# Low parts of the weights on two engines: VectorE makes those of a unit's first half, GpSimd those of the second

## The edit

The second half of every unit gets its `w_lo` from GpSimd, with a semaphore of its own. GpSimd's program is written out stage by stage, so that its small loads stand between the subtractions. The fourth group of channels of the convolution goes to VectorE.

```diff
-        hi_ready, lo_ready, w_used = sem("hi_ready"), sem("lo_ready"), sem("w_used")
+        hi_ready, lo0_ready, lo1_ready, w_used = sem("hi_ready"), sem("lo0_ready"), sem("lo1_ready"), sem("w_used")
...
         def half_is_split(u, h):
 
-            nc.tensor.wait_ge(lo_ready, u.value(2, 2 * RING + 1 + h))
+            place = u + h // 2
+            nc.tensor.wait_ge(lo1_ready if h % 2 else lo0_ready, place.value(1, RING + 1))
...
         def split_lo(u, h):
 
-            nc.vector.wait_ge(hi_ready, u.value(2, 1 + h))
-            nc.vector.tensor_tensor(half_of(w_lo, u, h), half_of(w_raw, u, h), half_of(w_hi, u, h).bitcast(F32),
-                                    ALU.subtract).then_inc(lo_ready, 1)
+            if h % 2 == 0:
+                nc.vector.wait_ge(hi_ready, u.value(2, 1 + h))
+                nc.vector.tensor_tensor(half_of(w_lo, u, h), half_of(w_raw, u, h), half_of(w_hi, u, h).bitcast(F32),
+                                        ALU.subtract).then_inc(lo0_ready, 1)
+
+        def pool_split(u):
+
+            nc.gpsimd.wait_ge(hi_ready, u.value(2, 2))
+            nc.gpsimd.tensor_tensor(half_of(w_lo, u, 1), half_of(w_raw, u, 1), half_of(w_hi, u, 1).bitcast(F32),
+                                    ALU.subtract).then_inc(lo1_ready, 1)
...
                 for h in range(2):
-                    sp.wait_ge(lo_ready, u.value(2, 1 + h))
+                    sp.wait_ge(lo1_ready if h else lo0_ready, u.value(1, 1))
                     fence(sp)
...
+            def three_units(u, n):
+
+                with pool.Fori(0, n) as j:
+                    for b in range(3):
+                        pool_split(At(u.const + b, *u.terms, (j, 3)))
...
+                with pool.Fori(0, R) as r:
+                    three_units(in_round(l, done + r)["u"] + 2, U_ROUND // 3)
...
-                            y_ = conv_y[:, 3, :]
-                            for k in range(TAPS):
-                                src = conv_in[:, 3, k:k + TT * P]
...
-                                    for tt in range(TT):
-                                        pool.tensor_scalar(conv_tmp[tt], src[:, tt * P:(tt + 1) * P], taps[:, 3, k:k + 1], None, ALU.mult)
...
                     for k in range(a, b):
                         dve.drain()
-                        for ch in range(3):
+                        for ch in range(4):
                             src = conv_in[:, ch, k:k + TT * P]
```

More of the change, by code:

```diff
@@ L486, in build @@
         merged2 = proj[:, :, 512:512 + DM]
-        conv_tmp = (w_ukv[:, :], w_router[:, :, :].rearrange("p a b -> p (a b)"))
         ATTN2 = (0, 1536, 2048)
@@ L858, in gate_up @@
                         for h in range(4):
-                            sp.wait_ge(lo_ready, u.value(2, 1 + h))
+                            sp.wait_ge(lo1_ready if h % 2 else lo0_ready, (u + h // 2).value(1, 1))
                             fence(sp)
@@ L896, in _ @@
                 for h in range(AHEAD):
-                    sp.wait_ge(lo_ready, end.value(2, 1 + h))
+                    sp.wait_ge(lo1_ready if h % 2 else lo0_ready, (end + h // 2).value(1, 1))
                     sp.sem_inc(landed[half_slot(end, h)], 32)
@@ L915, in _ @@
             pool.wait_ge(credits, 3)
-            with pool.Fori(0, DEPTH) as l:
+            def three_units(u, n):
+                with pool.Fori(0, n) as j:
+                    for b in range(3):
+                        pool_split(At(u.const + b, *u.terms, (j, 3)))
+            rho = pool.alloc_register("rounds_done_pool")
+            pool.reg_mov(rho, 0)
+            for l in range(DEPTH):
+                done = pool.snap(rho, min_val=0, max_val=4)
+                u = layer1(l, done)["u"]
+                if l == 0:
+                    pool_split(u)
+                    pool_split(u + 1)
                 pool.wait_ge(x_ready, 2 * l + 1)
@@ L919, in _ @@
                 for i, w in enumerate(("ln1_g", "ln1_b")):
-                    pool.dma_start(gains[:, i, :], d[w][bass.ds(l, 1), :].to_broadcast([P, DM])).then_inc(gains_in, 16)
-                pool.dma_start(sinks[:, :], d["c_sinks"][bass.ds(l, 1), :].to_broadcast([P, 8])).then_inc(small_in, 16)
+                    pool.dma_start(gains[:, i, :], d[w][l:l + 1, :].to_broadcast([P, DM])).then_inc(gains_in, 16)
+                pool.dma_start(sinks[:, :], d["c_sinks"][l:l + 1, :].to_broadcast([P, 8])).then_inc(small_in, 16)
                 for i, w in enumerate(("a_w_uk", "a_w_uv")):
-                    pool.dma_start(w_ukv[:, i * DH:(i + 1) * DH], d[w][bass.ds(l, 1), :, :].rearrange("a p n -> p (a n)")).then_inc(small_in, 16)
+                    pool.dma_start(w_ukv[:, i * DH:(i + 1) * DH], d[w][l:l + 1, :, :].rearrange("a p n -> p (a n)")).then_inc(small_in, 16)
+                three_units(u + 2, U_LAYER // 3)
                 pool.wait_ge(x_ready, 2 * l + 2)
@@ L926, in _ @@
                 for i, w in enumerate(("ln2_g", "ln2_b")):
[L927 to L935, removed]
-                        fence(pool)
-                        pool.dma_start(gains[:, 0, :], d["norm_pre_2"][bass.ds(l, 1), i, :].to_broadcast([P, DM])).then_inc(pre_in, 16)
-                        pool.wait_ge(x_ready, 3 * l + (2 * DEPTH + 1 + i))
-                        fence(pool)
[L940 to L956, removed]
-                            y_ = conv_y[:, 3, :]
-                            for k in range(TAPS):
-                                src = conv_in[:, 3, k:k + TT * P]
[L960 to L963, removed]
-                                    for tt in range(TT):
-                                        pool.tensor_scalar(conv_tmp[tt], src[:, tt * P:(tt + 1) * P], taps[:, 3, k:k + 1], None, ALU.mult)
[L966 to L974, removed]
@@ new lines, in _, with pre_gain @@
+                    pool.dma_start(gains[:, i, :], d[w][l:l + 1, :].to_broadcast([P, DM])).then_inc(gains_in, 16)
+                R = rounds_loop(pool, 1, l + 1)
+                with pool.Fori(0, R) as r:
+                    three_units(in_round(l, done + r)["u"] + 2, U_ROUND // 3)
+                pool.reg_add(rho, rho, R)
+            if stacks < 2:
+                return
+            done = pool.snap(rho, min_val=0, max_val=4)
+            def pre_gain(l, i):
+                pool.dma_start(gains[:, 0, :], d["norm_pre_2"][l:l + 1, i, :].to_broadcast([P, DM])).then_inc(pre_in, 16)
@@ new lines, in post_gain, with stage_gains @@
+            def post_gain(l, i):
+                pool.dma_start(gains[:, 1, :], d["norm_post_2"][l:l + 1, i, :].to_broadcast([P, DM])).then_inc(post_in, 16)
+            def stage_gains(l, i):
+                pool.wait_ge(x_ready, 3 * l + (2 * DEPTH + 1 + i))
+                fence(pool)
+                if i != 1:
+                    post_gain(l, i)
+                pool.wait_ge(normed_ready, 12 * l + (4 * i + 5))
+                fence(pool)
+                if i == 0:
+                    pre_gain(l, 1)
+                elif i == 2 and l < DEPTH - 1:
+                    pre_gain(l + 1, 0)
@@ new lines, in _ @@
+            pool.wait_ge(gain_used, 1)
+            fence(pool)
+            pre_gain(0, 0)
+            for l in range(DEPTH):
+                first, mixer, second = layer2(l, done)
+                stage_gains(l, 0)
+                three_units(first["u"] + 2, U_FFN // 3)
+                u = mixer["u"]
+                stage_gains(l, 1)
+                pool.memset(conv_in[:, :, 0:TAPS - 1], 0.0).then_inc(pad_ready, 1)
+                for j, w in enumerate(("conv_ln_g_2", "conv_ln_b_2")):
+                    pool.dma_start(conv_row[:, j * 512:(j + 1) * 512], d[w][l:l + 1, :].to_broadcast([P, 512])).then_inc(mixer_in, 16)
+                pool.dma_start(taps_raw[0:TAPS, :], d["conv_w_2"][l:l + 1, :, :].rearrange("a t n -> (a t) n")).then_inc(mixer_in, 16)
+                pool.dma_start(taps_raw[TAPS:TAPS + 1, :], d["conv_b_2"][l:l + 1, :]).then_inc(mixer_in, 16)
+                pool_split(u + 2)
+                pool_split(u + 3)
+                for st in PLAN2:
+                    kind = st["kind"]
+                    if kind == "lo":
+                        pool_split(u + (st["k"] + 2))
+                    elif kind == "conv_u":
+                        pool.wait_ge(conv_u_ready, l + 1)
+                        fence(pool)
+                        pool.dma_start(gla_gain, d["gla_norm_g_2"][l:l + 1, :].to_broadcast([P, 512])).then_inc(alpha_in, 16)
+                        pool.dma_start(b_alpha, d["gla_b_alpha_2"][l:l + 1, :].to_broadcast([P, 256])).then_inc(alpha_in, 16)
+                        pool.dma_start(w_alpha, d["gla_w_alpha_2"][l:l + 1, :, :].rearrange("a t n -> (a t) n")).then_inc(alpha_in, 16)
+                    elif kind == "conv_norm":
+                        pool.wait_ge(conv_mid_ready, l + 1)
+                        fence(pool)
+                        post_gain(l, 1)
+                        pre_gain(l, 2)
+                for k in range(31, U_MIX2 + 2):
+                    pool_split(u + k)
```

(12 more changed lines are left out.)

## The program it belongs to

```python
def first_block(x, ...):
    for l in range(DEPTH):
        y = mixer(x, w_in[l], a_w_uk[l], a_w_uv[l], c_sinks[l], w_branch[l], w_o[l], cos, sin)
        x = layer_norm(DN_ALPHA * x + y, ln1_g[l], ln1_b[l])
        y = moe(x, router_w, router_b, moe_w_gate[l], moe_w_up[l], moe_w_down[l])
        x = layer_norm(DN_ALPHA * x + y, ln2_g[l], ln2_b[l])
    return x

def second_block(x, ...):
    for l in range(DEPTH):
        h = rms_norm(x, norm_pre[l, 0])
        x = x + 0.5 * rms_norm(swiglu_ffn(h, ffn1_w_gate[l], ffn1_w_up[l], ffn1_w_down[l]), norm_post[l, 0])
        h = rms_norm(x, norm_pre[l, 1])
        m = hybrid_mixer(h, w_in[l], conv_w[l], conv_b[l], ...)   # conv: 31 taps, 512 channels
        x = x + rms_norm(m, norm_post[l, 1])
        h = rms_norm(x, norm_pre[l, 2])
        x = x + 0.5 * rms_norm(swiglu_ffn(h, ffn2_w_gate[l], ffn2_w_up[l], ffn2_w_down[l]), norm_post[l, 2])
    return x
```

## Where the time went without the edit

| what | before |
|---|---|
| median of three runs | 2496.9 us |
| the profiled execution's own time | 2499.25 us |
| its span in the trace | 2497.6 us |
| TensorE matmul busy | 2316.4 us (93%) |
| VectorE busy | 1757.9 us (70%) |
| ScalarE busy | 1389.7 us (56%) |
| GpSimd busy | 219.4 us (9%) |
| DMA, mean over the span | 199 GB/s |

### Its profile

How to read it: one execution, slowest core, us unless ns; L and a number is a source line. 1 busy time by engine, 2 the same in 40 slices (tenths; PEclk the granted TensorE clock), 3 DMA queues, 4 the chain that set the end, 5 groups by cost and what they waited for, 6 DMA issues and landing times.

```text
span 2497.6 us, 38803 instructions
## 1 busy us (share of the span) xinstructions
PE 2316.4 (93%) x10804; PEld 1885.3 (75%) x10804; DVE 1757.9 (70%) x2360; ACT 1389.7 (56%) x1828; POOL 219.4 (9%) x291
## 2 busy tenths in 40 slices
PE   8988899997988899997999988999999998989998
PEld 6766788876776688875887777778878877767887
DVE  5767788886767688896556777765565559777555
ACT  5543677774543577774445555554454465654544
POOL 0000000000000000000000690000000009600000
PEclk9989899999999899998999999999999999989999
DMA  7434699994434599995665443555655554444662
GB/s 250 131 121 133 218 337 342 338 324 162 144 108 132 200 339 345 342 340 171 191 186 162 151 150 120 193 183 183 189 177 188 183 168 132 144 144 154 203 186 99
DMA packets 277481, 497.24 MB, mean 199 GB/s; under 512 B 20480, under 2 KB 112816, under 8 KB 277344
## 3 DMA queue, kind: packets, MB, share of 16 engines
q1 hardware_dynamic: 273296, 482.12, 57.7%
q0 software_dynamic: 4048, 13.50, 1.8%
HBM read 494.50 MB, written 1.05 MB: 198 GB/s over the span
## 4 chain that ended last, share of the span: by engine, by line
PE 73%; DVE 10%; DVEq 5%; ACT 4%; issue 4%; DMA 2%; ACTq 1%; SPq 0%; PEldq 0%; PEld 0%; POOLq 0%
PE g_bank L572 15%; PE g_bank L574 14%; PE g_bank L573 14%; PE s_bank L574 8%; PE s_bank L572 8%; PE s_bank L573 8%; DVE w_lo L561 2%; DVEq L2427 1%; DVE conv_y L2433 1%; PE t_bank L1601 1%; ACT w_hi L556 1%; PE t_bank L1745 1%; DVEq L2079 1%; DMA w_raw<-in_w_in_dram 1%; DVE xt_lo L628 1%
## 5 line engine op out<-in xcount | busy, mean ns | idle before, releaser
L561 DVE TENSOR_TENSOR w_lo<-w_raw,w_hi 128x1024 fp32r<-128x1024 f32 x929 | 1116.1, 1229 | 400.0 <-ACT w_hi L556 372.9
L556 ACT ACTIVATE w_hi<-w_raw 128x1024 fp32r<-128x1024 f32 x929 | 967.2, 1058 | 515.5 <-PE g_bank L574 242.5
L572 PE MATMUL g_bank<-w_hi,xt_hi 128*128 128x512 f32 (+1 forms) x1152 | 469.2, 407 | 43.0 <-DVE w_lo L561 14.3
L573 PE MATMUL g_bank<-w_lo,xt_hi 128*128 128x512 f32 (+1 forms) x1152 | 458.1, 398 | 0.0
L574 PE MATMUL g_bank<-w_hi,xt_lo 128*128 128x512 f32 (+1 forms) x1152 | 458.0, 398 | 0.0
L572 PEld LDWEIGHTS g_bank<-w_hi,xt_hi 128*128 128x128 f32 x1152 | 225.4, 196 | 99.6 <-issue 31.1
L574 PEld LDWEIGHTS g_bank<-w_hi,xt_lo 128*128 128x128 f32 x1152 | 223.9, 194 | 48.1
L573 PEld LDWEIGHTS g_bank<-w_lo,xt_hi 128*128 128x128 f32 x1152 | 225.5, 196 | 43.9
L572 PE MATMUL s_bank<-w_hi,xt_hi 128*128 128x512 f32 x640 | 252.7, 395 | 0.0
L574 PE MATMUL s_bank<-w_hi,xt_lo 128*128 128x512 f32 x640 | 249.8, 390 | 0.0
L573 PE MATMUL s_bank<-w_lo,xt_hi 128*128 128x512 f32 x640 | 249.4, 390 | 0.0
(11 more groups left out here) (336 smaller groups left out, 2646.4 us busy)
## 6 DMA issues: line engine op xcount, KB each, us to landing
w_raw<-in_w_in_dram SPq DMA_DIRECT2D x192, 512.0 KB, 4.5
w_raw<-in_moe_w_gate_dram SPq DMA_DIRECT2D x128, 512.0 KB, 5.2
w_raw<-in_moe_w_up_dram SPq DMA_DIRECT2D x128, 512.0 KB, 5.4
w_raw<-in_moe_w_down_dram SPq DMA_DIRECT2D x128, 512.0 KB, 5.4
w_raw<-in_ffn_w_gate_dram SPq DMA_DIRECT2D x176, 256.0 KB, 2.9
w_raw<-in_ffn_w_up_dram SPq DMA_DIRECT2D x176, 256.0 KB, 3.1
w_raw<-in_ffn_w_down_dram SPq DMA_DIRECT2D x88, 512.0 KB, 3.4
w_raw<-in_w_branch_dram SPq DMA_DIRECT2D x40, 512.0 KB, 4.0
```

The source lines that it names most:

```text
L556: nc.scalar.activation(half_of(w_hi, u, h), half_of(w_raw, u, h), ACT.Copy).then_inc(hi_ready, 1)
L561: nc.vector.tensor_tensor(half_of(w_lo, u, h), half_of(w_raw, u, h), half_of(w_hi, u, h).bitcast(F32), ALU.subtract).then_inc(lo_ready, 1)
L572: nc.tensor.matmul(dst, a_hi, b_hi, start=first, stop=False)
L573: nc.tensor.matmul(dst, a_hi, b_lo, start=False, stop=False)
```

## Forecast, written ahead of the run

The prediction took TensorE to bound most stages, 93% of the span, with TensorE, VectorE and loads all near 3.1 us a unit in the experts. Adding 111 us there and taking 10 us back in dense units gave 2597, say 2600 us, range 2500 to 2690.

## Timing with the edit

The edit cost 6.7% of the run time.

| kernel | median us | lowest to highest |
|---|---|---|
| before | 2497.38 (four runs beside those of the changed kernel) | 2493.16 to 2498.52 |
| changed | 2664.26 | 2662.89 to 2665.89 |

The ratio is 1.0672, with a 95% interval of 1.0653 to 1.069: 167 us slower.

A forecast was written before the change was run, and what follows sets the result against it.

The forecast's parts named there:

- the term for the experts: Expert stages of two layers: a unit goes from 3.1 us to 3.7 us, 192 units x 0.58 = 111 us more.
- the one for all other stages: Dense units, outside the experts: TensorE time hides GpSimd's subtraction, and VectorE's shorter queue gives 10 us back.
- The mechanism: VectorE and GpSimd subtractions take turns, one engine waiting for the other; an expert unit then costs 1.23 + 2.45 = 3.7 us.
- GpSimd's price: GpSimd's 128x1024 subtraction in each unit: 2.45 us, the middle between 1.23 and 3.7 us.
- Dense units have more TensorE time to hide it; there I take 10 us back for VectorE's shorter queue.: Units outside the experts: GpSimd's subtraction is better hidden behind TensorE, and the kernel gains 10 us there.
- The other side: VectorE's and GpSimd's subtractions overlap; half of VectorE's 2% of the chain is gained, 25 us: 2472 us; faster 0.14.

## Review

### Why the prediction was right, and where its terms were off

The forecast was 2600 us, in a range of 2500 to 2690; the measured time is 2664 us. That it came so near is in part luck: the term for the experts was 46 us too high and the one for all other stages 111 us too low, so the two errors offset each other in part. (Its terms add up to 2598 us, not the 2597 written there.)

**The mechanism was right.** The main cause of the 167 us is that VectorE and GpSimd take turns when a VectorE operation has both inputs in SBUF and a GpSimd operation reads SBUF. In the experts VectorE's subtraction has a median of 3.28 us instead of 1.21, and GpSimd's 3.38 us instead of 2.35. When GpSimd only wrote zeros, held the half for about 2.1 us and read almost nothing, VectorE's subtraction never took more than 1.228 us, and the kernel took 2481.0 us. When GpSimd subtracted constants beside the old arrangement, and nobody waited for it, the kernel took 2925.2 us, against 2493.4 us without that work. The Trainium skill ("SBUF — State Buffer", section "Who interferes with whom") says that a VectorE instruction with two SBUF inputs contends with a GpSimd instruction that reads SBUF and not with one that only writes; both halves of this agree with these runs.

**GpSimd's price was right.** It was put midway between VectorE's 1.23 us and eight times a 128-column addition, at 2.45 us; subtractions that met no VectorE operation took 2.36 to 2.41 us. Between bounds as far apart as 1.23 and 3.7 us, the middle was a lucky choice. The Trainium skill's ratio of 1.96 to VectorE ("GPSIMD Engine Reference", section 3.1) agrees with the shortest of each: 2.35 / 1.21 = 1.94.

**The expert term was too large.** It took the experts to go from one unit in 3.1 us to one in 1.23 + 2.45 = 3.68 us: 192 units at 0.58 us, 111 us. It measured 65 us. The loss lies between the first product with a low part and the last in a layer of experts: its 96 units took 292.2 us there before and 326.2 us after, and in the second layer 292.1 and 324.7 us. So a unit went from 3.04 to 3.39 us. That is the median of GpSimd's subtraction with its waiting, 3.38 us: VectorE and GpSimd do take turns, but a turn of both is 0.3 us shorter than the sum of the two prices. That GpSimd's turn sets the pace agrees with the kernels whose GpSimd filled the half with zeros: 3.1 us of fills a unit, which read almost nothing, cost the experts the same 65 us, and 2.1 us of fills cost them 3 us.

**The step that failed is "Dense units have more TensorE time to hide it; there I take 10 us back for VectorE's shorter queue."** The stages outside the experts did not gain 10 us, they lost 101 us: 85 in the four mixers, 16 in the rest. GpSimd's slowness is indeed hidden there, since 3.1 us of fills a unit, longer than an undisturbed subtraction, saved 5 us outside the experts. What isn't hidden is that every VectorE operation with two SBUF inputs, not the subtraction alone, can now stand behind a GpSimd subtraction, and that the mixers wait for VectorE's chains (softmax, scan, convolution). The windows view of the first layer's second-stack mixer, before:

```profile
1349.00:1625.00 276.00, 250.62 (x1206) 203.44 (x1205) 209.00 (x303) 151.40 (x196) 103.05 (x131) 0.96 0.47 151
```

and the same stage of the changed kernel:

```profile
1450.00:1752.00 302.00, 257.30 (x1205) 208.93 (x1206) 213.27 (x295) 150.35 (x193) 106.17 (x49) 0.92 0.43 138
```

and of the kernel whose GpSimd filled the half with zeros twice:

```profile
1349.00:1617.00 268.00, 246.78 (x1204) 201.33 (x1204) 166.88 (x295) 151.29 (x196) 86.70 (x126) 0.97 0.48 156
```

Here VectorE lost 39 of its 77 subtractions, 48 us at their old length, and took on 31 operations of the convolution, some 15 us. Its busy time (the third pair of numbers) should have fallen, and with the fills it did, to 167 us with the same 295 operations; with GpSimd's subtractions it rose from 209 to 213 us. Waits for it grew: over both of these mixers ScalarE's softmax waited 51.4 us for VectorE where it had waited 31.3 us, and 25.9 us with the fills. The other waits behind the 85 us were not added up one by one. The freed queue was worth something: with the fills, so without the turns, the four mixers were 19 us shorter than before. The change turned that into 85 us of loss.

**The other side**, subtractions that overlap, was put at 2472 us. No run has them overlap; the nearest to it, the kernel whose GpSimd filled twice, took 2481 us.

**TensorE's clock took a share, smaller than TensorE's longer busy time.** Of the 166.5 us in the spans 101 are TensorE's idle time and 65 its longer busy time: the matmuls are as many as before, yet busy 2381.8 us instead of 2316.4, with the granted clock at 0.948 instead of 0.967. 34 of the 65 us lie outside the experts, 30 of these in the mixers; in the mixer above the clock is 0.92 instead of 0.96, where TensorE stood idle for 45 us instead of 25. The other 31 us lie in the experts and are not the clock's in the main: between 320 and 560 us it was granted at 0.99 (1.00 before), and there the first of each three products, the one before which TensorE waits, has a mean of 425 ns instead of 403, the other two 400 and 401 instead of 396 and 397. So part of that busy time looks like waiting; no run separates it. The forecast had no term for the clock.

**The convolution** was rightly left out of the sum: moved alone, it left the kernel at 0.9992 of its time (0.9981 to 1.0003).

What stays open: whether a GpSimd subtraction of 2.35 us would be free if VectorE never crossed it. Fills of 2.1 us were; a subtraction that reads without crossing was not to be had. The zeros that the fills leave in TensorE's operands were not separated from the missing reads. They don't explain VectorE's shorter subtractions, which don't touch that half; whether they bear on TensorE's clock (0.971 with two fills, 0.967 before) is not shown.

### What to carry to other kernels

Before giving VectorE's work to GpSimd, look at where VectorE's remaining operands lie: those with two SBUF inputs can wait behind every GpSimd operation that reads SBUF, and the busy time taken away (570 us here) may come back as longer operations (VectorE's busy time fell by 21 us here, though the convolution that it took on added only 4 us when moved alone). Look in the trace for a pair that overlaps: an operation that ends about one of its undisturbed durations after the other engine's end was waiting, not slow. What ran side by side unchanged here: VectorE's operations with an input in PSUM beside GpSimd's subtractions, and VectorE's operations with two SBUF inputs beside GpSimd's fills.

### What the runs showed of the hardware that was not expected

- The pair's cycle is a little shorter than the sum of the two: GpSimd's median is 3.38 us, and in the same stretch its subtractions start 3.34 us apart (median), against 1.21 + 2.35 = 3.56 us. Some 0.2 us of a turn overlaps. More than half of that is VectorE's: where its subtraction waited, it ends 1.08 us (median) after GpSimd's, not 1.21 us.
- A GpSimd fill of 1016 columns takes 948 ns, and VectorE's operations with two SBUF inputs run beside it unchanged. Some with one SBUF input do not: in the routing, the 128x128 comparison of a constant with a scalar has a mean of 281 ns before, 449 ns in the changed kernel and 492 ns where GpSimd filled the halves twice and read almost nothing. The Trainium skill ("SBUF — State Buffer", "Who interferes with whom") names this kind of operation among those that can use both of VectorE's port pairs and so contend with GpSimd; the trace agrees. A 128x64 copy within SBUF went from 190 ns before to 783 ns beside the same fills.
- ScalarE's copy of a half is untouched: a mean of 1058 ns before and 1059 ns after.
